# Modulation pairs moved into the merge, the output projection's second half tile by tile, and the first experts' rows gathered early

## The chip, the cores and the metric

The kernel runs on one core of a Trainium2 chip. The metric is the device time of one execution in microseconds (us); lower is better.

## The reference

Two layers of a hybrid trunk over 640 tokens (512 latent, 128 context tokens) of width 1024. What one layer computes, cut to what matters here:

```
sh1, sc1, gt1, sh2, sc2, gt2 = split(silu(cond) @ w_ada + b_ada, 6)   # two conditioning rows
h = rms_norm(x, norm1_g) * (1 + sc1) + sh1
parts = split_cols(h @ w_in)
y_a, y_b, y_c = short_conv(parts), gated_linear_attention(parts), window_attention(parts)
z = sigmoid(m_a) * (y_a @ w_branch[0]) + sigmoid(m_b) * (y_b @ w_branch[1]) + sigmoid(m_c) * (y_c @ w_branch[2])
x = x + gt1 * (z @ w_out)
h2 = rms_norm(x, norm2_g) * (1 + sc2) + sh2
x = x + gt2 * moe(h2)         # one of 4 groups, then 2 of its 4 experts; 16 experts of hidden width 256
```

After the second layer comes one more rms_norm. All of it is in fp32.

## The kernel before, in words

The tokens lie in five tiles of 128 (`TILES`; the last, `PT`, is the context). Products are made in three passes over operands split into a rounded high part and a low remainder. Five engine programs (`sync`, `gpsimd`, `scalar`, `vector`, `tensor`) run in parallel, each strictly in its written order, tied by semaphores.

**Weights.** Until the experts, weights come in units of at most 128 x 1024 in the order `ORDER`; `ITEMS` is that order with the modulation weights (`ada`, two 512 KB loads per k-step) and bias rows (`rows`) put in. SP issues the loads in that order into six slots (`raw`), and item i waits until the item six before it is free: a unit when GpSimd has split it (`split`, two operations into one of three rings `w_hi`, `w_lo`), an ada item when TensorE has used it, a rows item when VectorE has added it (`add_rows`). GpSimd splits a unit when the unit three before it is used.

**Modulation.** Six blocks of 1024 in three pairs; `ada_quad` is one of eight k-steps of a pair, four matmuls into a bank. `add_rows` makes the pair's row, ScalarE stores it to DRAM and loads it back to all partitions (`store_mod`, `load_mod`). Pair 0 (shift and scale of the first norm) is needed first; pair 1 has the first gate and the second shift, pair 2 the second scale and the second gate. In layer 0 pair 1's quads stand between the transposes of the normalised tiles (`B_BEFORE`), in layer 1 ahead of them; pair 2's stand in the merge, one in each n. The next layer's pair 0 is done between projection and experts, in two batches of four quads. In layer 0, SP issues the layer's small vectors (`load_small`) after the sixth item.

**Stages of a layer.** Norm and transposes of five tiles; the input projection and the three mixers; the merge, eight blocks n of 128 channels, each with TensorE's features mB, yB, mC, yC, then VectorE's products and the split of z; the output projection (`tokens`) in two halves of 512 columns, each as four units over all five tiles; VectorE's gated addition to x; after all tiles ScalarE's squares and one root, then VectorE's second norm tile by tile (two buffers, stored to DRAM as the experts' source), TensorE's transposes and router products, the routing on VectorE. Then the ranks of tokens within experts, sixteen one-hot matrices and matmuls that give each expert's 128 token indices (`sidx`); GpSimd gathers an expert's rows by them, from the first expert on when all sixteen are known; TensorE transposes the rows and runs the experts, with ScalarE and VectorE making the split weights, while SP loads twelve slots ahead. At the end GpSimd gathers each token's two expert rows, ScalarE weighs the first, VectorE adds them up and into x.

In layer 1 ScalarE issues the loads of the first norm's rows (`modB`, `modA`) once all expert weights are split, behind its weighing of the last tile, and makes the roots after that. The final norm takes its roots after the last tile and its gain from a load issued then.

## Time and profile before

| What | us |
|---|---|
| median of three runs (lowest, highest) | 2199.62 (2198.98, 2199.97) |
| profiled execution | 2205.33 |
| its span, first to last instruction | 2203.5 |
| TensorE busy | 1898.1 |
| VectorE busy | 1098.0 |
| ScalarE busy | 673.7 |
| GpSimd busy | 623.4 |

The median is the time to compare; the span belongs to the one profiled execution, and the rows further down are from it, in us from the span's start. PE is TensorE, DVE VectorE, ACT ScalarE, POOL GpSimd, SPq, ACTq and POOLq the queues on which an engine issues transfers; L1705 is line 1705 of the kernel. In a timeline a line gives start, length, engine, line, operation, output and inputs, count, and in brackets the idle time of the engine before it with what ended it. Granted clock 1.00 is TensorE at 2.4 GHz, 0.50 at 1.2 GHz.

### The profile page before, as it was taken

Reading aid. Unit: us, or ns where it says so; the run is one execution under the profiler, and the core shown is the slowest. Engines: PE = TensorE matmul, PEld = TensorE weight load, DVE = VectorE, ACT = ScalarE, POOL = GpSimd, SP = SyncE. Lnnn points to the kernel's source line nnn. Section 1 sums busy time; section 2 is a strip of 40 time slices with the busy share of each in tenths; the row PEclk is TensorE's granted clock in tenths of the full one; section 3 lists DMA queues with packets and bytes.
Section 4 is the critical chain, followed back from the end, with each engine's and each line's share of the span. In section 5 each row is a group of like instructions: output and inputs, shape, how many; then the busy total and the mean of one; then the engine's idle time right before and its main releaser. Section 6 shows DMA issues by size and latency. Waiting matters only on the chain.

```text
span 2203.5 us, 31294 instructions
## 1 busy us (share of the span) xinstructions
PE 1898.1 (86%) x11778; PEld 1658.1 (75%) x11778; DVE 1098.0 (50%) x1518; ACT 673.7 (31%) x962; POOL 623.4 (28%) x421
## 2 busy tenths in 40 slices
PE   2599999999999996599739999999999999739980
PEld 0399999888899884377518999988889997727760
DVE  0326666444232315688673367654432232358884
ACT  1133331243200002377532332224330000227772
POOL 0243333222355430000124333322224554000001
PEclk7799999999999996799959999999999999759995
DMA  8722222111345354799973222211114534159984
GB/s 269 233 72 59 54 64 55 45 51 51 92 118 146 105 194 163 258 377 375 320 271 98 55 63 63 61 46 45 51 57 120 155 105 182 67 184 344 377 297 172
DMA packets 304193, 325.92 MB, mean 148 GB/s; under 512 B 48400, under 2 KB 246160, under 8 KB 304064
## 3 DMA queue, kind: packets, MB, share of 16 engines
q1 hardware_dynamic: 271456, 237.39, 34.9%
q10 hardware_dynamic: 25120, 59.49, 7.3%
q0 software_dynamic: 7488, 27.27, 3.3%
q8 instruction: 87, 1.43, 0.3%
q14 instruction: 42, 0.34, 0.0%
HBM read 290.17 MB, written 33.91 MB: 147 GB/s over the span
## 4 chain that ended last, share of the span: by engine, by line
PE 73%; DVE 9%; ACT 6%; DMA 4%; issue 4%; DVEq 2%; SPq 1%; ACTq 1%; POOL 0%; PEldq 0%; POOLq 0%
PE ps L1705 44%; PE ps L1719 7%; PE ps L2122 5%; PE ps L1960 3%; ACT w_hi L1081 3%; DVE w_lo L1619 2%; PE ps L1807 2%; PE ps L2113 1%; PE ps L2077 1%; PE ps L1951 1%; DMA modA<-mod_scratch 1%; ACT yo L1098 1%; PE ps L1818 1%; DMA yg<-expert_scratch,pos 1%; PE ps L1828 1%
## 5 line engine op out<-in xcount | busy, mean ns | idle before, releaser
L696 POOL CAST w_hi<-raw 128x1024 fp32r<-128x1024 f32 (+2 forms) x182 | 173.0, 951 | 973.6 <-PE ps L1705 795.4
L1705 PE MATMUL ps<-hT_hi,w_hi 128*128 128x320 f32 (+1 forms) x1760 | 409.9, 314 | 3.8 <-DVE hT_lo L1171 3.8
L698 POOL TENSOR_TENSOR w_lo<-raw,w_hi 128x1024 fp32r<-128x1024 f32 (+2 forms) x182 | 401.0, 2203 | 28.4 <-issue 2.5
L1705 PE MATMUL ps<-hT_lo,w_hi 128*128 128x320 f32 (+1 forms) x1760 | 402.5, 310 | 0.0
L1705 PE MATMUL ps<-hT_hi,w_lo 128*128 128x320 f32 (+1 forms) x1760 | 402.2, 310 | 0.0
L1705 PEld LDWEIGHTS ps<-hT_hi,w_hi 128*128 128x128 f32 (+1 forms) x1760 | 292.7, 188 | 15.5 <-issue 7.6
L1705 PEld LDWEIGHTS ps<-hT_lo,w_hi 128*128 128x128 f32 (+1 forms) x1760 | 294.5, 187 | 1.1
L1705 PEld LDWEIGHTS ps<-hT_hi,w_lo 128*128 128x128 f32 (+1 forms) x1760 | 294.1, 187 | 1.1
L726 POOL DMA_INDIRECT xg<-h_scratch,sidx x32 | 30.2, 943 | 447.0 <-PE ps L2113 266.9
L2122 PE MATMUL ps<-w_hi,xT_hi 128*128 128x512 f32 x256 | 109.7, 429 | 40.0 <-DVE w_lo L1619 40.0
L1036 ACT ACTIVATE sg<-ps 128x640 f32<-128x640 f32 x32 | 22.6, 705 | 336.1 <-PE ps L1705 336.1
L1732 PE MATMUL ps<-raw,condT 128*2 128x512 f32 x384 | 65.8, 780 | 63.8 <-DMA raw<-in_w_ada 45.9
L1619 DVE TENSOR_TENSOR w_lo<-raw,w_hi 128x1024 fp32r<-128x1024 f32 x96 | 113.2, 1220 | 13.0 <-ACT w_hi L1081 11.5
L1619 DVE TENSOR_TENSOR w_lo<-raw_more,w_hi 128x1024 fp32r<-128x1024 f32 x96 | 113.3, 1220 | 10.9 <-ACT w_hi L1081 10.9
L1081 ACT CAST w_hi<-raw_more 128x1024 fp32r<-128x1024 f32 x96 | 97.6, 1048 | 31.1 <-PE ps L2122 21.9
L1081 ACT CAST w_hi<-raw 128x1024 fp32r<-128x1024 f32 x96 | 96.6, 1050 | 30.3 <-PE ps L2122 20.1
L2122 PE MATMUL ps<-w_lo,xT_hi 128*128 128x512 f32 x256 | 102.9, 402 | 0.0
L2122 PE MATMUL ps<-w_hi,xT_lo 128*128 128x512 f32 x256 | 102.5, 400 | 0.0
L2122 PEld LDWEIGHTS ps<-w_hi,xT_hi 128*128 128x128 f32 x256 | 49.6, 194 | 69.0 <-DVE w_lo L1619 60.3
L1705 PE MATMUL ps<-yT_hi,w_hi 128*128 128x320 f32 x384 | 91.9, 320 | 3.2 <-ACT sgA L960 3.2
L1705 PE MATMUL ps<-yT_lo,w_hi 128*128 128x320 f32 x384 | 87.4, 308 | 0.0
L1705 PE MATMUL ps<-yT_hi,w_lo 128*128 128x320 f32 x384 | 87.3, 308 | 0.0
(266 smaller groups left out, 3179.1 us busy)
## 6 DMA issues: line engine op xcount, KB each, us to landing
raw<-in_w_in SPq DMA_DIRECT2D x108, 512.0 KB, 4.1
raw<-in_w_ada SPq DMA_DIRECT2D x96, 512.0 KB, 5.8
raw_more<-in_w_exp_down SPq DMA_DIRECT2D x72, 256.0 KB, 6.8
raw<-in_w_exp_gate SPq DMA_DIRECT2D x68, 256.0 KB, 6.0
raw<-in_w_exp_up SPq DMA_DIRECT2D x68, 256.0 KB, 7.7
expert_scratch<-yo ACTq DMA_DIRECT2D x32, 512.0 KB, 6.1
...
```

The source lines that it names most:

```text
L696: nc.gpsimd.tensor_copy(w_hi[:, ring, 0:n], raw[:, slot, 0:n])
L698: nc.gpsimd.tensor_tensor(w_lo[:, ring, 0:n], raw[:, slot, 0:n], w_hi[:, ring, 0:n].bitcast(F32), ALU.subtract).then_inc(s_split, 1)
L726: nc.gpsimd.indirect_dma_start(out=xg[:, e % 2, :], out_offset=None, in_=h2_d, in_offset=bass.IndirectOffsetOnAxis(ap=sidx[:, e:e + 1].bit ...
L1036: A(in_two(sg[:, i, :]), two(merge_pair(n, 2 * i)), ACT.Sigmoid).then_inc(s_sig, 1)
L1081: nc.scalar.copy(w_hi[:, j % SPL, :], raw_slot(j % EXU)).then_inc(r_hi, 1)
L1619: V.tensor_tensor(w_lo[:, j % SPL, :], raw_slot(j % EXU), w_hi[:, j % SPL, :].bitcast(F32), ALU.subtract).then_inc(r_lo, 1)
L1705: ins = mm(ps[0:m, 2 * b + c, 0:HT], w[:, k * m:(k + 1) * m], act_pair[h][:, chunk0 + k, HT * c:HT * (c + 1)], start=(k == 0 and i == 0), ...
L1719: ins = mm(ps[:, bank(t), :], act_pair[h][:, k, t * P:(t + 1) * P], w[:, cols], start=(k == 0 and i == 0), stop=(k == KC - 1 and i == 2))
L1732: ins = mm(ps[32 * c:32 * c + 2, ada_bank(l, p), :], condT[:, k, :], rows_, start=(k == 0), stop=(k == KC - 1))
L1807: ins = mm(psf[:, 1536 * d + n * DV:1536 * d + (n + 1) * DV], zb[o:o + CHUNK, d, t * P:(t + 1) * P], v_sb[o:o + CHUNK, h, t, :], start=Tru ...
L1960: ins = mm(dst, v[:, kv * HD:(kv + 1) * HD], pT[:, b % 2, i * P:(i + 1) * P], start=(i == 0), stop=(i == len(vals) - 1))
L2122: ins = mm(ps[:, 4 + e % 2, :], (xT_hi, xT_lo)[h][:, e % 2, k, :], w[:, 512 * kk:512 * kk + 512], start=(k == 0 and q == 0), stop=(k == KC ...
```

## The change

- Pair 1's quads leave the layer's start. Pairs 1 and 2 are both done in the merge: a quad after mB and one after mC, pair 1 for n below 4, pair 2 from 4 on. Their bank numbers change; the added rows are made after n = 3 and n = 7, and pair 1's row is stored within n = 4.
- In layer 0 the small vectors are issued behind pair 0's weights and rows.
- The projection's second half runs tile by tile over four units that are all split before (a fourth ring, `w_more`, in the merge's buffers; the last two units change places). VectorE adds a tile, ScalarE makes its root, VectorE its norm; TensorE transposes a tile's norm behind the next tile's product, and its router product one tile later. The first four quads of the next layer's pair 0 come behind the last tile's product, the others behind the routing.
- Indices of experts 0 and 1 (`EARLY`) are taken after the third one-hot, into their own bank; GpSimd gathers those rows then. TensorE's experts start when all indices are known, as before.
- In layer 1 SP issues the loads of `modB` and `modA`, ahead of its unit loads. ScalarE makes each tile's root once that tile is added up; the final norm likewise, with a reciprocal for each tile.

The diff, cut to its core:

```diff
-ORDER += [("out", j) for j in range(8)]
+ORDER += [("out", j) for j in (0, 1, 2, 3, 4, 5, 7, 6)]
...
+def merge_quad(n, i):
+    return 1 + n // (KC // 2), 2 * (n % (KC // 2)) + i
...
-    items += ada_items(l, 1, range(KC)) + [("rows", l, 1)]
     for u, (what, n) in enumerate(ORDER):
         items.append(("unit", l, u))
-        if what == "mB":
-            items += ada_items(l, 2, [n])
-            if n == KC - 1:
-                items.append(("rows", l, 2))
+        if what in ("mB", "mC"):
+            p, k = merge_quad(n, what == "mC")
+            items += ada_items(l, p, [k])
+            if k == KC - 1:
+                items.append(("rows", l, p))
...
-B_BEFORE = ((3, 4, 5, 6, 7), (KC,) * TILES)
+EARLY = 2
...
+        mrow = at("mrow", [P, 512], F32, o_m + 8192)
+        w_more = at("w_more", [P, 2, 1024], F32R, o_m)
+        otmp = at("otmp", [P, 2, 512], F32, o_ht + 8192)
...
+        def ring_of(u):
+            return {UNITS - 2: SPL, UNITS - 1: (UNITS - 5) % SPL}.get(u, u % SPL)
...
+        def ring_before(u):
+            return UNITS - 5 if u == UNITS - 1 else u - SPL
...
-            return ((0 if l == 0 else 4), 2, 6)[p]
+            return ((0 if l == 0 else 7), 6, 7)[p]
...
+                    sp.wait_ge(r_lo, SET + EXU + done * ROUND_UNITS)
+                    hold(sp)
+                    for dst, b in ((modB, 0), (modA, 1)):
+                        for g in range(2):
+                            sp.dma_start(dst[:, g, :], mod_d[g:g + 1, b, :].broadcast_to([P, D])).then_inc(s_modl, 16)
...
-                    if i == RAW - 1:
+                    if i == (2 * KC if l == 0 else RAW - 1):
...
+                if ring_of(u) == SPL:
+                    pool.wait_ge(s_z, SET + (l + 1) * KC)
+                elif u >= SPL:
+                    pool.wait_ge(s_used, SET + l * UNITS + ring_before(u) + 1)
...
-                    pool.wait_ge(r_slots, SET + 2 * g + 2)
+                    pool.wait_ge(r_slots, SET + 3 * g + 1)
                     for e in range(NE):
+                        if e == EARLY:
+                            pool.wait_ge(r_slots, SET + 3 * g + 2)
...
+            def root(t, done_):
                 act.drain()
                 A(junk[:, :], x[:, t, :], ACT.Square, accum_out=ss[:, t:t + 1])
                 act.drain()
-                A(sd[:, t:t + 1], ss[:, t:t + 1], ACT.Sqrt, bias=eps, scale=1.0 / D).then_inc(s_sd, 1)
+                A(sd[:, t:t + 1], ss[:, t:t + 1], ACT.Sqrt, bias=eps, scale=1.0 / D).then_inc(done_, 1)
...
-                    act.wait_ge(r_lo, SET + EXU + before * ROUND_UNITS)
-                    load_mod(modB, 0, s_modl)
-                    load_mod(modA, 1, s_modl)
                     for t in range(TILES):
-                        first_root(l, t, before)
+                        wait_added(t, before)
+                        root(t, s_sd)
                     act.dma_start(x_d.rearrange("(t p) d -> p t d", p=P), x[:, :, :]).then_inc(s_xsav, 16)
...
+                        if n == KC // 2 and i == 0:
+                            store_mod(l, 1)
...
+                for t in range(TILES):
+                    act.wait_ge(s_x1, SET + l * 2 * TILES + TILES + t + 1)
+                    root(t, s_sd)
+                    if t:
+                        copy_h2(t - 1)
+                    act.wait_ge(s_h, SET + (l * 2 + 1) * TILES + t + 1)
+                    act.dma_start(h2_d[t * P:(t + 1) * P, :], hbuf[:, t % 2, :]).then_inc(s_h2s[t % 2], 16)
+                load_mod(gt, 5, s_gtl)
+                copy_h2(PT)
...
+            before = rounds_before(act, DEPTH)
             for t in range(TILES):
+                wait_added(t, before)
+                root(t, s_fsd)
...
+                    if n % (KC // 2) == KC // 2 - 1:
+                        add_rows(l, 1 + n // (KC // 2))
...
+                        V.tensor_tensor(otmp[:, t % 2, :], ps[:, 5 + t % 3 if hf else t, :], gt[:, gl(t), c0:c0 + 512], ALU.mult)
...
+                        if hf:
+                            dve.wait_ge(s_sd, SET + (l * 2 + 1) * TILES + t + 1)
+                            V.reciprocal(rstd[:, t:t + 1], sd[:, t:t + 1])
+                            dve.drain()
+                            if t == 0:
+                                dve.wait_ge(s_modl, SET + 16 * 8 * (l + 1))
+                            norm_tile(l, 1, t)
...
+                    def slots(e0, e1):
+                        dve.wait_ge(r_idx, SET + (done + r) * NE + e1)
+                        V.tensor_reduce(stok[:, e0:e1], ps[:, 4 if e1 <= EARLY else 5, 2 * e0:2 * e1].rearrange("p (e i) -> p e i", i=2), AX.X, ALU.add)
+                        dve.drain()
+                        V.tensor_copy(sidx[:, e0:e1], stok[:, e0:e1]).then_inc(r_slots, 1)
...
+                        if e == EARLY + 1:
+                            slots(0, EARLY)
...
+                dve.wait_ge(s_fsd, SET + t + 1)
+                V.reciprocal(rstd[:, t:t + 1], sd[:, t:t + 1])
+                dve.drain()
+                if t == 0:
+                    dve.wait_ge(s_fg, SET + 16)
...
+                if l and p == 0 and k == 0:
+                    pe.wait_ge(s_x1, SET + (l - 1) * 2 * TILES + TILES + 3)
...
-                    ada_quad(l, 2, n)
+                    ada_quad(l, *merge_quad(n, 0))
...
+                    ada_quad(l, *merge_quad(n, 1))
...
+                for j in range(4):
+                    tokens(l, "out", j, zT, lambda t: t, s_out_tile)
+                def out_tile(t):
+                    if t == 1:
                         pe.wait_ge(s_mrow, SET + l * ADA_PAIRS + 3)
-                    for j in range(4):
-                        tokens(l, "out", 4 * hf + j, zT, lambda t: (5 * hf + t) % 8, s_out_tile)
+                    if t >= 3:
+                        pe.wait_ge(s_x1, SET + l * 2 * TILES + TILES + t - 2)
+                    for i in range(4):
+                        u = UNITS - 4 + i
+                        if t == 0:
+                            pe.wait_ge(s_split, SET + l * UNITS + u + 1)
+                        j = ORDER[u][1] - 4
+                        for kk in range(2):
+                            for q, (w, h) in enumerate(passes(ring_of(u))):
+                                ins = mm(ps[:, 5 + t % 3, :], zT[h][:, 2 * j + kk, t * P:(t + 1) * P], w[:, 512 * kk:512 * kk + 512],
+                                         start=(i == 0 and kk == 0 and q == 0), stop=(i == 3 and kk == 1 and q == 2))
+                    if t < PT:
+                        ins.then_inc(s_out_tile, 1)
+                    else:
+                        ins.then_inc(s_used, 4)
+                def turn_h2(t):
+                    pe.wait_ge(s_h, SET + (l * 2 + 1) * TILES + t + 1)
+                    if t == 0:
+                        pe.wait_ge(s_x1, SET + l * 2 * TILES + TILES)
+                    if t >= 2:
+                        pe.wait_ge(s_h2T, SET + l * TILES + t - 1)
+                    for k in range(KC):
+                        ins = tr(psf[:, 1024 * (t % 2) + k * P:1024 * (t % 2) + (k + 1) * P], hbuf[:, t % 2, k * P:(k + 1) * P], ident)
+                    ins.then_inc(s_hps, 1)
+                def route(t):
+                    pe.wait_ge(s_h2T, SET + l * TILES + t + 1)
+                    for k in range(KC):
+                        ins = mm(ps[:, 4, t * 32:t * 32 + NG + NE], h2T[:, t % 2, k, :], w_rt[:, k, :], start=(k == 0), stop=(k == KC - 1))
+                    ins.then_inc(s_rl, 1)
+                for t in range(TILES):
+                    out_tile(t)
+                    if t >= 1:
+                        turn_h2(t - 1)
+                    if t >= 2:
+                        route(t - 2)
                 if l + 1 < DEPTH:
-                    pe.wait_ge(s_x1, SET + l * 2 * TILES + TILES)
                     for k in range(KC // 2):
                         ada_quad(l + 1, 0, k)
-                pe.wait_ge(s_x1, SET + (l + 1) * 2 * TILES)
-                for t in range(TILES + 1):
-                    if t < TILES:
-                        pe.wait_ge(s_h, SET + (l * 2 + 1) * TILES + t + 1)
-                        if t >= 2:
-                            pe.wait_ge(s_h2T, SET + l * TILES + t - 1)
-                        for k in range(KC):
-                            ins = tr(psf[:, 1024 * (t % 2) + k * P:1024 * (t % 2) + (k + 1) * P], hbuf[:, t % 2, k * P:(k + 1) * P], ident)
-                        ins.then_inc(s_hps, 1)
-                    if t >= 1:
-                        pe.wait_ge(s_h2T, SET + l * TILES + t)
-                        for k in range(KC):
-                            ins = mm(ps[:, 7, (t - 1) * 32:(t - 1) * 32 + NG + NE], h2T[:, (t - 1) % 2, k, :], w_rt[:, k, :], start=(k == 0), stop=(k == KC - 1))
-                        ins.then_inc(s_rl, 1)
+                route(PT - 1)
+                turn_h2(PT)
+                route(PT)
...
-                    pe.wait_ge(r_slots, SET + (done + r) * 2 + 1)
+                    pe.wait_ge(r_slots, SET + (done + r) * 3 + 2)
```

## Rows read from the trace of the kernel before

**Rows 1.** Stretches of the span, the merge and the expert stage of layer 0: us; busy us of each engine; granted clock, DMA share, GB/s.

```profile
595.00:768.00 173.00, 170.87 (x1168) 162.68 (x1160) 50.41 (x47) 10.95 (x16) 89.39 (x62) 1.00 0.44 124
...
900.00:1100.00 200.00, 165.36 (x768) 125.90 (x768) 151.02 (x160) 134.29 (x145) 17.79 (x20) 0.96 0.98 337
```

**Rows 2.** Chain of waits, pieces at both layers' starts: start us, us, what.

```profile
39.62 7.23 DMA raw<-in_w_ada
...
58.23 14.84 DMA modA<-mod_scratch
...
93.98 14.24 PE ps L1705 x96
...
1157.60 16.79 PE ps L1705 x96
```

**Rows 3.** Stretches of 5 us at the start of layer 0, columns as before.

```profile
25.00:30.00 5.00, 0.44 (x4) 0.00 (x0) 0.00 (x0) 4.17 (x7) 0.00 (x0) 0.50 0.53 27
```

**Rows 4.** Timeline of TensorE, one modulation k-step inside the merge.

```profile
594.56 1.04 PE L1732 MATMUL ps<-raw,condT 128*2 128x512 f32 x8
```

**Rows 5.** Line 611's DMA issues inside the merge: time to landing.

```profile
DMA to landing us min/median/max: 3.9/4.4/5.8
```

**Rows 6.** Timelines of GpSimd and VectorE in the merge of layer 0.

```profile
600.63 2.79 POOL L698 TENSOR_TENSOR w_lo<-raw,w_hi 128x1024 fp32r<-128x1024 f32 x1
...
676.83 0.82 DVE L1473 TENSOR_TENSOR sg<-sg,ps 128x640 f32<-128x640 f32 x1 [8.81 <-PE ps L1705]
...
681.28 0.82 DVE L1479 TENSOR_TENSOR zT_lo<-zacc,zT_hi 128x640 fp32r<-128x640 f32 x1
```

**Rows 7.** Timeline of TensorE, output projection's second half and what follows, layer 0.

```profile
799.12 0.50 PE L1719 MATMUL ps<-w_hi,zT_hi 128*128 128x512 f32 x1 [0.55 <-DVE x L1495]
...
826.79 2.76 PE L1732 MATMUL ps<-raw,condT 128*2 128x512 f32 x24
833.23 1.88 PE L1732 MATMUL ps<-raw,condT 128*2 128x512 f32 x8 [3.67 <-DMA raw<-in_w_ada]
...
842.33 1.90 PE L2077 MATMUL ps<-w_rt,h2T 128*128 128x20 f32 x16
```

**Rows 8.** Timeline of VectorE, the first half's last addition and the router logits.

```profile
804.49 0.69 DVE L1495 TENSOR_TENSOR x<-x,hbuf 128x512 f32<-128x512 f32 x1
...
867.81 0.26 DVE L1505 TENSOR_TENSOR lgt<-ps,b_rt 128x100 f32<-128x100 f32 x1 [13.41 <-PE ps L2077]
```

**Rows 9.** Timeline of ScalarE, roots tile by tile before layer 1.

```profile
1127.19 1.28 ACT L771 ACT_TABLE_LOAD   x1
...
1134.86 0.29 ACT L771 ACTIVATE small<-small,con 128x1 f32<-128x1 f32 x1
```

**Rows 10.** Timeline of all engines, from the one-hots to the first expert.

```profile
883.63 11.86 DVE L1594 TENSOR_TENSOR onehot<-con,rkm 128x640 bf16<-128x640 f32 x16 [1.88 <-issue]
...
898.46 1.11 POOL L726 DMA_INDIRECT xg<-h_scratch,sidx  x1 [88.47 <-issue]
...
905.65 1.97 PE L2113 MATMUL ps<-con,xg 128*128 128x128 f32 x8 [9.81 <-DMA xg<-h_scratch,sidx]
```

**Rows 11.** Timeline of all engines, the expert stage's end in both layers.

```profile
1094.91 0.94 POOL L736 DMA_INDIRECT yg<-expert_scratch,pos  x1 [43.91 <-DMA expert_scratch<-yo]
...
1135.10 2.04 DVE L1157 SCALAR_TENSOR_TENSOR hbuf<-x,small,modA 128x1024 f32<-128x1024 f32 x1 [4.22 <-DMA modA<-mod_scratch]
...
2158.84 0.94 POOL L736 DMA_INDIRECT yg<-expert_scratch,pos  x1 [44.28 <-DMA expert_scratch<-yo]
...
2184.53 1.23 DVE L1673 TENSOR_TENSOR x<-x,yg 128x1024 f32<-128x1024 f32 x1
```

**Rows 12.** Timeline of VectorE, the final norm.

```profile
2193.74 0.19 DVE L1678 RECIPROCAL small<-small 128x5 f32<-128x5 f32 x1 [7.98 <-ACT small L1139]
```

**Rows 13.** DMA issues by line: count, KB each, median us to landing.

```profile
raw<-in_w_out SPq DMA_DIRECT2D x16, 512.0 KB, 14.4
...
gt<-in_final_norm_g SPq DMA_DIRECT2D x1, 512.0 KB, 3.7
```

100 lines of the change are left out of this document (27 added, 73 removed).

## Prediction

> **What bounds the kernel now.** I read the stretches first, to cut the span into stages, then the chain of waits, then the timelines around each edited place. Two layers run the same stages. In the merge TensorE is busy 170.9 of 173 us at full clock, with the DMA engines at 0.44 [rows 1]; whatever is added to TensorE there costs its full length. In the expert stage DMA shows 0.98 and 337 GB/s [rows 1], but the chain there alternates between TensorE, ScalarE and VectorE and no transfer ends a wait. The other places hold TensorE's idle time: the start of layer 0, which is a chain of transfers (the last first-pair weights, then the modulation round trip with its 14.84 us load) [rows 2]; the stretch from the output projection to the first expert; the hand-over to layer 1; the final norm. The change moves work from these places into the merge, so the question is a balance.
>
> **A. Start of layer 0.** Two things go. The small loads stood between ada load 6 and 7 in SP's order, and from 25 to 30 us the DMA engines moved 27 GB/s [rows 3]; now they stand behind the 16 ada loads and rows. And the eight k-steps of pair 1 (16 loads of 512 KB) no longer follow, so the modulation load meets quiet queues. The last ada load landed at 46.85 (39.62 + 7.23) [rows 2]. Ten loads are 5.2 MB; at the 337 GB/s of the expert stage [rows 1] they need 15.6 us. Issued as slots come free from about 18 us, behind the x load, the last would land near 39: 8 us gained. From there the old chain took 26.2 us to 73.07 (58.23 + 14.84) [rows 2]. The load at its end moves 2 MB: 6.2 us at 337 GB/s, plus issue, so I take about 9 for 14.84, and the 8 KB store some 4 less without competition: 10 us gained. Against that: the quads no longer keep TensorE busy between the transposes. Layer 1 has no quads there already, and its first two features took 16.79 us where layer 0's took 14.24 [rows 2]: 2.6 us, and 1 us for a slower last transpose. GpSimd's first splits now fall under VectorE's norms; beside such splits a 1024-column VectorE operation took 2.04 us, alone 1.23 [rows 11]; over three of them 2.4 us. Net -12 us. Bounds: -6 (the tiny transfers, now behind, hold up the modulation load) to -19 (no losses).
>
> **B. Merge.** A quad occupies TensorE 1.04 us, 1.07 with its gap [rows 4]. Eight more per layer: +8.6, twice +17.1. They were hidden before (under transfers in layer 0, under the expert rows' return in layer 1); here they have no cover. Slots: each n has eight SP items instead of six, on six slots. The tightest are the yC and mB units issued when the mB quad frees its slots: yC is needed 11.7 us later, mB 15.3 (7.1 us for a wide feature by the 14.24 for two [rows 2], half for a narrow one). With landing in 4.4 us, at most 5.8 for a wide unit [rows 5], and a split of 2.79 plus 1.04 before it [rows 6], both arrive with 2 to 5 us to spare. One is late: the rows item of pair 1 sits in the slot of mC of n = 4, and is freed by VectorE's row addition after z of n = 3. In the trace z of an n ends 5.4 us after its last matmul (682.1 against 676.8) [rows 6]; plus 0.7 for the addition, 4.4 landing and 3.9 split gives 14.5 us, where TensorE wants the unit 11.7 us after. A stall of 3 us per layer, +6. Bounds 0 to +12 (the clock falls too). The rows of pair 2 now hold back only the fifth out unit, which has the whole first half (27.7 us) as cover; out units 2 and 3 come earlier than before. Total +23.
>
> **C. Second half of the projection, norm, routing.** Before: the second half starts at 799.12, ends at 826.8 [rows 7] and the logits are read at 867.81 [rows 8], 68.7 us. 120 matmuls in 27.7 us are 5.5 us a tile. New chain from start 0: TensorE does tiles 0 and 1 until 11.1. VectorE is still on the first half: it ended at 805.18, 6.1 us after the start [rows 8]. Then tile 0: multiply and add 1.5, ScalarE's root 1.6 plus one table load of 1.28 [rows 9], reciprocal, and the norm's two operations of some 1.25 (the 1.23 of [rows 11]): h of tile 0 at 14.5. TensorE waits 3.4 us and its clock may fall (I put 1.7). From there a tile costs TensorE 5.5 + 1.1 (eight transposes; 1.97 near half clock [rows 10]) + 1.9 (routing [rows 7]) = 8.5 us, VectorE 1.5 + 1.6 + 2.8 = 6, so TensorE sets the pace: route 2 ends near 42.5 to 43. Layer 0 then does four quads; three have data, the fourth waits for a slot's reload as now, where TensorE stood 3.67 us for it [rows 7]; ends near 50. Then route 3, transpose 4, ScalarE's copy and route 4: logits near 56.5, against 68.7: -12. Layer 1 has no quads and ends near 50 of its some 62: -11.5. The four units must be split: out 6 waits for out 3's use, 3.5 us of split against 4.2 us of matmuls ahead of it; covered. Its first-half wait on x (banks 5 + t mod 3) also goes, 0.5 us. Bounds each: -6 (VectorE and ScalarE set the pace, clock at half) to -15.
>
> A table rule could undo this. After its one table load the trace has a Sqrt and four Square-Sqrt pairs in 6.7 us, to 1135.15, with no second load [rows 9], 1.6 a pair; the alternation costs nothing. The Trainium skill (ScalarE: Activation LUTs, Table sets: the hidden batching unit) asks for calls to be batched by set and puts each switch at about 2.66 us. By the row my sum stands; by two switches a tile at the page's figure, an estimate, VectorE's chain of 6 us would be over 11 and C would bring nothing.
>
> **D. Early gather.** The first gather began at 898.46, and TensorE stood 9.81 us until 905.65 for its rows [rows 10]. Indices of experts 0 and 1 now come after three of sixteen one-hot steps of 0.74 us [rows 10], near 886.9: gather from 888, rows near 895. TensorE still waits for all indices, 0.5 us later than now, near 897.2. So 8.4 us are gained, and the wait for rows is gone. Next late: the first weights. They are issued from the same moment as the first one-hot, 883.7; four slots are 2.1 MB, 6.2 us at 337 GB/s, in time. -8.5 per layer, -17. Bounds -3 (weights set the start) to -9 each.
>
> **E. Hand-over to layer 1.** Without pair 1's 8 MB the returning rows have less competition. In layer 0, from the first gather's issue (1094.91) to the first norm (1135.10) took 40.2 us, because modA landed that late; at the end of layer 1, without other loads, x was complete 26.9 us after the first issue (2158.84 to 2185.76) [rows 11]. The modulation loads now go out on SP at about 1087, before the gathers, and cost ScalarE nothing. Against it the six unit loads (2.7 MB) and splits under VectorE: 3 us. Norm starts about 30 us after the first gather: -10. Bounds -5 to -14. ScalarE's roots run behind the row additions, as each waits for its own tile.
>
> **F. Final norm.** VectorE waited 7.98 us for all roots [rows 12]. Now it waits for the gain, issued after the last tile, 3.7 us to land [rows 13]; five separate reciprocals cost 1.1 us more. -3 (bounds -1 to -4).
>
> Sum: -12 + 23 - 23.5 - 17 - 10 - 3 = -42.5. The profiled execution took 2205.33 (span 2203.5, 1.8 around it), so 2163 for it; the median of the runs is 2199.62, 5.7 lower, so **2157**.
>
> **Rivals.**
> 1. The tail overlaps less: in C the pace is VectorE's and ScalarE's with TensorE at 1.2 GHz (it gives -6 instead of -12 each), and D is cut to -4 by weights. For it: C and D are chains over three engines with many waits. Against: each step was priced singly. 2157 + 11 + 9 = 2177.
> 2. Starts go better: A -19, E -14, no stall in B: 2157 - 7 - 4 - 6 = 2140. For it: quiet queues; against: the tiny transfers remain.
> 3. Slower: the merge becomes bound by slots. If yC and mB landed later than about 9.7 us after issue, each n would stall. It decides at 9.7 + 42.5/16 = 12.4 us: there the whole gain is eaten. At 14.4 us, the median of the out units, loaded in company with x and the modulation rows [rows 13], 16 stalls of 4.7 us give +75, 2232. For it: order on SP is strict and quads free two slots together. Against: 8.4 MB more over 181 us is 46 GB/s beside 124, under half of 337, and wide units land in 5.8 us at most [rows 1, 5].
> 4. Tables switch twice a tile: VectorE's chain becomes 6 + 2.6 = 8.6 us a tile, later roots outrun the additions; some +18, 2175. Against: one load in nine calls [rows 9].
> 5. Nothing measurable: A and E bring nothing, since transfers only change places, and stalls of B double. 2157 + 22 + 6 + rival 1 = 2205.
>
> **Chances.** Forecast 0.57 (its own range 2146 to 2169), rival 1 0.20, rival 2 0.13, rival 3 0.04, rival 4 0.02, rival 5 0.04. Leaving out the last of rival 2 and rivals 3 and 5, the range is 2138 to 2182. A measurement here tells 0.2 per cent (4.4 us) from no change. Faster: 0.57 + 0.20 + 0.13 + 0.02 and a little of rival 5, 0.93; same 0.03; slower 0.04.
>
> **What would show it.** A: first feature at about 82 instead of 93.98, at half clock for a few us. B: a merge of some 23.3 us per n instead of 22.3, with one wait of 2 to 5 us on GpSimd's split of mC at n = 4. C: from the second half's start to the logits 56 and 50 us, with a wait near tile 0's transposes. D: TensorE's first expert transposes no longer released by the gather. E: first norm of layer 1 about 30 us after the first return gather, modA not in the chain. F: VectorE's first final multiply released by the gain's load. Waits on split units in every n of the merge would make it wrong, as would a first expert released by weights.

## The result, and the profile after

The changed kernel takes 2183.15 us (median of 5 runs, 2180.98 to 2187.70) where the kernel before took 2198.98 (2193.20 to 2199.97): ratio 0.9935, 95% interval 0.9916 to 0.9953. In a second comparison it was 2183.46 against 2201.91, ratio 0.992 (0.9904 to 0.9937). It is faster by 16 to 18 us, less than one per cent, where 42.5 were forecast; 2183 lies just above the range's upper end, 2182. Its profiled execution took 2180.98 (span 2178.9).

To see where the time went, I cut each trace at the same marks: the first feature matmul of a layer, VectorE's first product in the merge, the first matmul of the output projection, the read of the logits, the first expert's first matmul, ScalarE's last copy of expert rows, and the end. The lengths between the marks, in us, worked out from the timelines' start times ("out": projection to logits; "rout": logits to the first expert; "exps": the experts; "hand" and "final": from the last copy of expert rows to the next layer's first feature or to the end; the rows after the first four belong to the experiments):

```
                    start mixers merge   out  rout  exps  hand  mixers merge   out  rout  exps final
before              93.98 505.44 169.82 98.57 43.30 178.11 68.38 508.93 169.83 93.18 42.02 182.65 49.29
before, 2nd trace   93.47 506.43 169.83 99.27 43.33 178.33 68.71 508.82 169.83 89.97 42.02 178.80 49.29
after               80.19 507.35 182.28 91.64 34.89 178.37 67.10 507.26 184.87 82.79 33.48 182.42 46.26
after, 2nd trace    80.33 509.03 183.23 91.28 34.68 178.37 67.21 507.43 182.30 84.83 33.49 182.79 45.33
handover_back       78.48 507.51 185.87 91.70 34.73 178.41 61.24 508.94 183.34 84.69 33.51 182.65 45.43
back_held           78.48 508.43 185.87 90.06 34.51 180.13 56.04 508.17 182.38 82.14 33.49 182.52 45.48
pair1_l1_start      78.61 508.63 183.31 90.61 34.52 182.29 75.28 508.97 169.83 85.04 33.51 178.75 45.35
pairs_back          80.39 506.78 169.83 89.18 34.86 180.46 67.18 507.36 169.83 84.73 33.53 178.23 45.84
early_undone        80.77 508.03 185.69 90.22 41.92 182.70 66.21 508.31 182.25 82.35 40.64 178.73 45.08
small_early         88.82 508.48 185.83 89.74 35.00 180.11 68.21 509.21 183.25 84.71 33.51 182.73 45.60
before_small_late   81.02 505.84 169.82 99.59 43.31 180.54 66.83 507.91 169.82 89.83 42.01 178.69 49.09
turns_late          78.25 506.94 186.05 88.49 34.76 180.37 68.02 507.09 184.84 77.19 33.61 180.75 45.44
rows_early          79.05 508.65 181.10 90.48 34.75 180.78 67.66 507.33 181.09 83.00 33.51 182.56 45.24
quads_spread        80.16 507.37 185.74 89.19 34.50 180.65 67.31 507.51 182.47 84.98 33.49 182.67 45.76
best                81.88 506.29 169.83 87.93 34.79 180.86 66.09 508.31 169.83 78.56 33.54 178.13 45.66
combined            79.20 507.57 181.15 85.40 34.48 182.45 55.67 508.39 181.32 77.99 33.47 180.74 45.55
combined_l1         77.94 507.21 181.41 85.17 34.50 182.33 66.06 508.23 171.82 76.53 33.48 178.48 45.79
```

By the means of both traces of each kernel, the parts of the prediction came to: A -13.5 (forecast -12), B +26.7 (+23), C -15.2 (-23.5), D -17.1 (-17), E -1.4 (-10), F -3.5 (-3). Together -24 against -42.5. The spans' means differ by 21.2 us (2200.8 and 2179.6), since stages that the change doesn't touch came out 2.8 us longer, and the timed medians by 16 to 18.

Stretches of the changed kernel, the merges of both layers, columns as in [rows 1]. The merge is longer at the same full clock, with more GB/s, and TensorE still busy 97 to 98 per cent:

```profile
584.00:768.00 184.00, 179.56 (x1224) 163.22 (x1222) 50.04 (x48) 10.56 (x15) 91.80 (x64) 1.00 0.55 170
1648.00:1832.00 184.00, 178.62 (x1207) 162.27 (x1205) 56.20 (x48) 10.56 (x15) 90.74 (x64) 0.99 0.55 168
```

**Merge, step n = 4 of layer 1.** Timelines of VectorE, SyncE, GpSimd and TensorE. VectorE adds pair 1's rows, only then SyncE can load the weight mC of n = 4 into that slot; GpSimd waits 6.11 us for it and TensorE 1.98 for GpSimd's split. This step took 27.2 us where the others took 23.45 (22.29 before):

```profile
1735.58 0.68 DVE L1208 TENSOR_TENSOR mrow<-ps,raw 98x512 f32<-98x512 f32 x1
1736.28 0.38 SPq L633 DMA_DIRECT2D raw<-in_w_in  x1
1741.08 1.04 POOL L725 CAST w_hi<-raw 128x1024 fp32r<-128x1024 f32 x1 [6.11 <-DMA raw<-in_w_in]
1744.77 0.53 PE L1739 MATMUL ps<-hT_hi,w_hi 128*128 128x320 f32 x2 [1.98 <-POOL w_lo L727]
```

**Merge, its end in layer 0.** Timeline of VectorE before, then timelines of GpSimd, VectorE and TensorE after. VectorE's last cast of z, 0.49 us before, takes 2.47 beside one of GpSimd's splits, and the projection waits for it 5.35 us instead of 3.37; layer 1 shows the same 2.47 and 5.35:

```profile
767.79 0.49 DVE L1477 CAST zT_hi<-zacc 128x640 fp32r<-128x640 f32 x1
```

```profile
765.78 2.73 POOL L727 TENSOR_TENSOR w_lo<-raw,w_hi 128x1024 fp32r<-128x1024 f32 x1
766.39 2.47 DVE L1503 CAST zT_hi<-zacc 128x640 fp32r<-128x640 f32 x1
769.82 0.80 PE L1753 MATMUL ps<-w_hi,zT_hi 128*128 128x512 f32 x1 [5.35 <-DVE zT_lo L1505]
```

**Second half of the projection, layer 0.** Timelines of TensorE, ScalarE and VectorE; they answer to [rows 7, 8]. A turn is TensorE's eight transposes of a normed tile, a routing its router product. TensorE waits 3.80 us for the first normed tile, and the matmuls behind that wait take 0.63 instead of 0.39 us. The fourth quad waits 3.72 us for a slot's load; behind it a routing takes 3.60 us, twice what it took before the wait, and the logits come at 861.46:

```profile
810.28 1.28 ACT L791 ACT_TABLE_LOAD   x1
814.79 1.97 PE L2114 MATMUL ps<-con,hbuf 128*128 128x128 f32 x8 [3.80 <-DVE hbuf L1187]
817.41 0.63 PE L2099 MATMUL ps<-w_lo,zT_hi 128*128 128x512 f32 x1
817.60 0.30 ACT L791 ACTIVATE small<-small,con 128x1 f32<-128x1 f32 x1
833.09 1.86 PE L2121 MATMUL ps<-w_rt,h2T 128*128 128x20 f32 x16
849.52 1.89 PE L1769 MATMUL ps<-raw,condT 128*2 128x512 f32 x8 [3.72 <-DMA raw<-in_w_ada]
851.34 3.60 PE L2121 MATMUL ps<-w_rt,h2T 128*128 128x20 f32 x16
857.82 3.60 PE L2121 MATMUL ps<-w_rt,h2T 128*128 128x20 f32 x16 [1.10 <-ACT h2T L1078]
861.46 0.26 DVE L1532 TENSOR_TENSOR lgt<-ps,b_rt 128x100 f32<-128x100 f32 x1 [14.90 <-PE ps L2121]
```

Two stretches, the row of tiles and what stands behind the fourth quad, columns as in [rows 1]: TensorE's granted clock is 1.00 in the first and 0.50 in the second.

```profile
823.00:846.00 23.00, 22.80 (x150) 18.19 (x148) 11.61 (x15) 7.04 (x12) 0.00 (x0) 1.00 0.15 53
850.00:862.00 12.00, 10.90 (x52) 8.58 (x48) 0.44 (x2) 2.29 (x2) 0.00 (x0) 0.50 0.92 355
```

**First gather.** Timelines of VectorE, GpSimd and TensorE; they answer to [rows 10]. The gather leaves at 881.31, among the one-hots, and TensorE's turn of its rows is released by VectorE's last slots, no more by a transfer:

```profile
880.12 0.17 DVE L1622 CAST sidx<-stok 128x2 int32<-128x2 f32 x1
881.31 1.43 POOL L757 DMA_INDIRECT xg<-h_scratch,sidx  x1 [77.52 <-issue]
890.92 1.94 PE L2169 MATMUL ps<-con,xg 128*128 128x128 f32 x8 [0.73 <-DVE sidx L1622]
```

**Hand-over to layer 1.** A piece of the chain of waits before; then, after, SyncE's timeline, a piece of the chain of waits and timelines of GpSimd and VectorE; they answer to [rows 11]. The modulation loads and the first units go out from 1072.82 to 1088, just ahead of and over the store of the last expert rows. That store takes 7.79 us, where the chain of waits before has 3.66 (first fence). GpSimd's splits then run while VectorE adds the returned rows, and VectorE's operations of 1.23 us take up to 3.22:

```profile
1090.26 3.66 DMA expert_scratch<-yo
```

```profile
1072.82 0.81 SPq L645 DMA_DIRECT2D modB<-mod_scratch  x2
1073.67 0.99 SPq L645 DMA_DIRECT2D modA<-mod_scratch  x2
...
1080.14 5.14 SPq L633 DMA_DIRECT2D raw<-in_w_in  x3
...
1075.76 7.79 DMA expert_scratch<-yo
...
1084.62 0.94 POOL L768 DMA_INDIRECT yg<-expert_scratch,pos  x1 [48.15 <-issue]
...
1111.81 3.14 POOL L727 TENSOR_TENSOR w_lo<-raw,w_hi 128x1024 fp32r<-128x1024 f32 x1
...
1112.82 3.22 DVE L1704 TENSOR_TENSOR yg<-yg,gt 128x1024 f32<-128x1024 f32 x1
...
1118.59 2.71 DVE L1185 SCALAR_TENSOR_TENSOR hbuf<-x,small,modA 128x1024 f32<-128x1024 f32 x1
```

**Final norm.** Timelines of SyncE and VectorE; the second answers to [rows 12]. The roots are there, the gain's load is now waited for, as said:

```profile
2165.10 0.33 SPq L703 DMA_DIRECT2D gt<-in_final_norm_g  x1
...
2168.83 1.28 DVE L1716 SCALAR_TENSOR_TENSOR x<-x,small,gt 128x1024 f32<-128x1024 f32 x1 [3.50 <-DMA gt<-in_final_norm_g]
```

### The profile page after: what moved, and what is told of

Same layout as the page of the kernel before. It is cut to its first block, busy times and chain, and to the rows that moved or that the text cites. A ratio compares the mean times of both kernels' runs of the same rounds, so it can differ in the third digit from the quotient of the medians.

```text
span 2178.9 us, 31324 instructions
## 1 busy us (share of the span) xinstructions
PE 1892.1 (87%) x11778; PEld 1653.2 (76%) x11778; DVE 1116.9 (51%) x1533; ACT 676.4 (31%) x974; POOL 626.5 (29%) x421
## 4 chain that ended last, share of the span: by engine, by line
PE 71%; DVE 9%; ACT 6%; issue 6%; DMA 3%; DVEq 2%; ACTq 1%; POOL 1%; POOLq 0%; SPq 0%; PEldq 0%
PE ps L1739 42%; PE ps L2178 5%; PE ps L1753 5%; ACT w_hi L1111 3%; PE ps L1989 3%; DVE w_lo L1652 2%; PE ps L1837 2%; PE ps L1769 2%; PE ps L2099 2%; DMA raw<-in_w_ada 2%; PE ps L2169 1%; ACT yo L1128 1%; PE ps L1980 1%; PE ps L1848 1%; PE ps L1858 1%
## 5 line engine op out<-in xcount | busy, mean ns | idle before, releaser
L725 POOL CAST w_hi<-raw 128x1024 fp32r<-128x1024 f32 (+2 forms) x180 | 178.6, 992 | 957.0 <-PE ps L1739 670.5
L727 POOL TENSOR_TENSOR w_lo<-raw,w_hi 128x1024 fp32r<-128x1024 f32 (+2 forms) x180 | 390.6, 2170 | 37.6 <-issue 12.4
L2178 PE MATMUL ps<-w_hi,xT_hi 128*128 128x512 f32 x256 | 109.5, 428 | 40.2 <-DVE w_lo L1652 40.2
L1652 DVE TENSOR_TENSOR w_lo<-raw,w_hi 128x1024 fp32r<-128x1024 f32 x96 | 113.1, 1219 | 13.1 <-ACT w_hi L1111 11.5
L1499 DVE TENSOR_TENSOR sg<-sg,ps 128x640 f32<-128x640 f32 x16 | 13.1, 822 | 156.2 <-PE ps L1739 156.2
L1792 PE MATMUL ps<-con,hbuf 128*128 128x128 f32 x80 | 19.7, 426 | 83.4 <-DVE hbuf L1187 83.4
L1739 PEld LDWEIGHTS ps<-yT_hi,w_hi 128*128 128x128 f32 x384 | 62.7, 188 | 34.8 <-ACT sg L1057 25.9
```

The source lines that it names most:

```text
L725: nc.gpsimd.tensor_copy(hi[:, 0:n], raw[:, slot, 0:n])
L727: nc.gpsimd.tensor_tensor(lo[:, 0:n], raw[:, slot, 0:n], hi[:, 0:n].bitcast(F32), ALU.subtract).then_inc(s_split, 1)
L1652: V.tensor_tensor(w_lo[:, j % SPL, :], raw_slot(j % EXU), w_hi[:, j % SPL, :].bitcast(F32), ALU.subtract).then_inc(r_lo, 1)
L1739: ins = mm(ps[0:m, 2 * b + c, 0:HT], w[:, k * m:(k + 1) * m], act_pair[h][:, chunk0 + k, HT * c:HT * (c + 1)], start=(k == 0 and i == 0), ...
L2178: ins = mm(ps[:, 4 + e % 2, :], (xT_hi, xT_lo)[h][:, e % 2, k, :], w[:, 512 * kk:512 * kk + 512], start=(k == 0 and q == 0), stop=(k == KC ...
```

## The experiments

Theory after these traces: E was given back by the loads that the change puts ahead of the expert rows, and by GpSimd beside VectorE; C was mis-sized by what the clock does behind each wait; B is paid at full length. Rivals: each of the prediction's terms was right and the traces misled; or the small gain is one execution's. Ratios are to the kernel before, with their 95% intervals. The expectations of after_again, handover_back and pair1_l1_start count merge and hand-over between wider marks, some 4 and 8 us more than the table.

**after_again and before_again: both kernels once more, unchanged.**

> The changed kernel once more, unchanged, for a second set of times and a second trace. Theory: the gain seen is real and steady, ratio to the kernel before 0.992 to 0.995, and each stage repeats to about 1 us (merge of layer 0 186 us, of layer 1 188 us, hand-over from the last expert to the first feature of layer 1 75 us). Rival: a part of what the first trace of after showed was that execution's own (then a stage differs by 3 us or more, the slow stores and the slowed VectorE operations of the hand-over above all).

> The kernel before once more, for a second trace of it. Theory: the prediction's terms were read from an execution that took 2205 us, 6 us above the kernel's median; a second trace is then shorter by some 5 us, and the difference sits in stages where transfers end a wait (the start of layer 0, the hand-over between the layers, the store of the normed rows), not in the merge. Rival: the stages repeat to 1 us each, and only the way a profiled execution runs lies above the timed ones.

Measured: ratio 0.992 (0.9904 to 0.9937); before's second trace took 2199.92. The stages that the change touches repeat within 1 us, save the merge (1 and 2.6 us, the step n = 4) and the out stage of layer 1 (2 us after, 3.2 us before). So the gain is real, the hand-over's 67 us too: neither one execution nor one trace made them, and both rivals fall. My guess on before's 6 us above its median was wrong in its places: they lie in layer 1's out stage (3.2) and its experts (3.9), not in a start.

**handover_back: the modulation loads of layer 1 back on ScalarE.**

```
- sp.wait_ge(r_lo, SET + EXU + done * ROUND_UNITS)   # then modB, modA on SP
  for i, item in enumerate(ITEMS[l]):
+     elif l: sp.wait_ge(r_lo, SET + done * ROUND_UNITS + i + 1)
...
+ act.wait_ge(r_lo, SET + EXU + before * ROUND_UNITS)
+ load_mod(modB, 0, s_modl); load_mod(modA, 1, s_modl)
```

> The changed kernel with one part undone: the loads of modB and modA of layer 1 go back to ScalarE's queue, and SyncE's first six loads wait one by one as before. Theory: this part bought only 1 to 2 us, since the loads sent ahead of the last expert rows' store and GpSimd's early splits give back the wait for modA; so 2184 to 2187 us, with 74 to 77 us between the last expert's work and the first feature. Rival (the forecast's term): it bought 10 us and the shortfall lies elsewhere; so 2191 to 2195 us and 84 us there.

Measured: 2177.48 us, ratio 0.9894 (0.9876 to 0.9912); hand-over 61.24 instead of 67.1 us. Both expectations missed: this part of the change costs 6 us. The edit undoes two things at once, the place of the modulation loads and the wait ahead of the units; they were not tried apart. Timelines of SyncE, ScalarE, GpSimd and VectorE in this kernel:

```profile
1054.97 3.18 SPq L615 DMA_DIRECT2D raw<-in_w_in  x1
1058.28 5.16 SPq L633 DMA_DIRECT2D raw<-in_w_in  x3
...
1077.74 0.34 ACTq L1128 DMA_DIRECT2D expert_scratch<-yo  x1
...
1081.72 0.94 POOL L763 DMA_INDIRECT yg<-expert_scratch,pos  x1 [43.25 <-issue]
...
1110.21 3.21 DVE L1702 TENSOR_TENSOR yg<-yg,gt 128x1024 f32<-128x1024 f32 x1
```

The units are loaded from 1055 on, some 20 us before the expert stage ends, as their slots come free; the change's one wait for all of the last twelve splits (r_lo), put ahead of the modulation loads, had pushed them to 1074.7 to 1088. From the store's issue to the first gather it is 3.98 us here (1077.74 to 1081.72), 8.86 in the changed kernel (1075.76 to 1084.62).

**back_held: the same, with GpSimd's splits of layer 1 held.**

```
+ pool.wait_ge(s_h, SET + l * 2 * TILES + TILES)   # l = 1, before its first split
```

> The kernel of handover_back (61.2 us from the last expert rows' copy to the first feature of layer 1) with GpSimd's splits of layer 1 held until the last first norm is written. Theory: its splits beside VectorE stretch seven of its full-width operations from 1.23 us to 1.9 to 3.2 us, 7 to 8 us in all, and nothing needs the splits before the last turn; so 53 to 55 us there and 2169 to 2172 us. Rival: the first feature then waits for its splits (2 us for the first unit, 3.5 us for the second) and VectorE's stretched operations stood behind the landings of the gathers; so 60 to 63 us there and 2177 us.

Measured: 2169.96 us, ratio 0.9868 (0.9847 to 0.9888); hand-over 56.04, 5.2 us less than in handover_back. VectorE's row additions all take 1.23 to 1.28 us, as its timeline shows; the theory holds, its size was 2 us smaller than the lengthened operations summed to:

```profile
1104.41 1.23 DVE L1705 TENSOR_TENSOR x<-x,yg 128x1024 f32<-128x1024 f32 x1
...
1106.91 1.23 DVE L1703 TENSOR_TENSOR yg<-yg,gt 128x1024 f32<-128x1024 f32 x1
```

In the changed kernel's rows the two engines seem to take turns: VectorE's operation of 1112.82 ends at 1116.04, 1.09 us behind the end of GpSimd's subtraction beside it (1111.81 + 3.14), so most of its 3.22 us may be waiting. The Trainium skill (SBUF — State Buffer, Who interferes with whom) says that a VectorE instruction with both inputs in SBUF contends with a GpSimd instruction that reads SBUF, since they share a port pair. The pair of rows at 1111.81 and 1112.82, against 1.23 without a neighbour, agrees.

**pair1_l1_start and pairs_back: the merge's second pair back at the layer's start, in layer 1 alone, and in both layers with the hand-over undone.**

```
+ AT_START = (1,)          # pairs_back: (0, 1), with handover_back's edit
  def layer_items(l):
+     if l in AT_START: items += ada_items(l, 1, range(KC)) + [("rows", l, 1)]
...
  for t in range(TILES):
+     while l in AT_START and quads < B_BEFORE[l][t]: ada_quad(l, 1, quads); quads += 1
```

> The changed kernel with the second modulation pair of layer 1 alone put back at that layer's start (its eight quads ahead of the turns, its rows behind them, the loads ahead of the layer's first units); layer 0 keeps two pairs in the merge. Theory: in the merge a quad is paid at its full length, at the start of layer 1 it stands behind TensorE's wait for the first norm and costs little; the merge of layer 1 falls from 188.7 to about 176 us and the start grows by 0 to 6 us: 2170 to 2178 us. Rival: the sixteen loads at the start delay the first units' loads and the gathers by as much as the merge gains: 2181 to 2187 us.

> The changed kernel with the merge's second pair and the hand-over undone in both layers: pair 1 of each layer is again at the layer's start, with the quads between the turns as in the kernel before, one quad per step of the merge, and the loads of modB and modA on ScalarE's queue. What stays of the change is the second half tile by tile, the early gather and the final norm. Theory: of the change these three parts alone gain (about 14, 17 and 4 us), and the pair that was moved into the merge pays back at the start of layer 0 (14 us) and at the hand-over what it costs in the two merges (13 us each) and no more; start 94 us, merges 169.8 us, hand-over 67 to 69 us: 2163 to 2170 us, faster than the changed kernel. Rival (the forecast's terms): the pair's move was worth 12 at the start of layer 0 and, with the hand-over, 10 at that of layer 1, against 23 in the merges, so nothing: 2182 to 2186 us.

Measured: pair1_l1_start 2179.49 us, ratio 0.9904 (0.9887 to 0.992), between the two expectations; the merge of layer 1 falls by 12.5 to 15 us to 169.83, its start grows by 8. Those 8 us are not the price of the pair alone. The first norm starts 28.6 us after the first gather, earlier than in the changed kernel (34.0), but then TensorE stands 18.07 us for the fourth quad's weights: SyncE issues layer 1's small loads from 1080.37 to 1107.66, between the sixth and the seventh of the pair's sixteen loads. Timelines of SyncE and TensorE:

```profile
1080.93 8.90 SPq L598 DMA_DIRECT2D b_gate<-in_gla_b_gate  x2
...
1113.38 1.89 PE L1783 MATMUL ps<-raw,condT 128*2 128x512 f32 x8 [18.07 <-DMA raw<-in_w_ada]
```

Layer 1's small loads behind its pair were not tried.

pairs_back 2153.53 us, ratio 0.9795 (0.9773 to 0.9818), 10 us under the theory: both merges are at 169.83, the hand-over is at 67.18, but the start of layer 0, expected at 94, stays at 80.39. So the pair's move cannot be what shortened that start. The edit leaves the small loads in their new place, which the expectation did not count; small_early and before_small_late try that. From handover_back (ratio 0.9894) pairs_back differs by the pair's place alone, which is therefore worth 22 to 24 us against the change.

**early_undone: one slot count for all gathers.**

```
- if e == EARLY + 1: slots(0, EARLY)
...
+ slots(0, EARLY)
  slots(EARLY, NE)
```

> The changed kernel with the early gather undone: GpSimd waits for all slots, and VectorE reads the first two experts' slots with the others behind the last one-hot. Theory (the forecast's term): the gather's transfer, the turn and the casts lie behind the sixteen one-hots again, 42 to 43.5 us instead of 33.5 to 34.9 from the logits to the first expert's matmuls, 8.5 us in each layer: 2198 to 2202 us. Rival: the first expert's weights, not its rows, end that wait, and no more than 3 us per layer come back: 2183 to 2189 us.

Measured: 2198.20 us, ratio 1.0001 (0.9984 to 1.0018); logits to first expert 41.92 and 40.64 us, 7.1 us more than with the early gather in each layer. In this reverse form D is worth 1.4 us a layer less than forecast; the weights' rival falls.

**small_early and before_small_late: the place of the small loads alone.** In the changed kernel back to where they were, and the other way round in the kernel before:

```
- if i == (2 * KC if l == 0 else RAW - 1):
+ if i == RAW - 1:
      load_small(l)
```

> The changed kernel with one line undone: the fifteen small loads of layer 0 (gate biases, convolution weights, routing weights) go out behind SyncE's sixth load again, in the middle of pair 0's sixteen loads, instead of behind its rows. Theory: those small loads hold SyncE's queue for 18.8 us in the trace of before, so the late half of pair 0 is late, and their place, not the second pair's, made the 13 us at the start; the first feature comes at 92 to 95 us again and the kernel takes 2194 to 2198 us. Rival (the forecast's step): pair 1's absence made it, the start stays at 80 to 82 us and the time at 2183 to 2185 us.

> The kernel before with that one line of the change alone: the small loads of layer 0 behind the rows of pair 0, pair 1 still at the start of each layer. Theory: the start falls from 94 to 80 or 81 us and nothing else moves: 2184 to 2188 us against 2199. Rival: pair 1's loads, behind the small ones now, come later and are waited for in its turn: 88 to 94 us and 2192 to 2199 us.

Measured: small_early 2191.59 us, ratio 0.9961 (0.9943 to 0.9979), start 88.82; before_small_late 2186.65 us, ratio 0.9947 (0.9931 to 0.9963), start 81.02. One moved line in the kernel before gives 12.7 of the 13.5 us; the timeline has eleven small loads on SyncE's queue, not fifteen. In small_early the start falls short of the 92 to 95 us expected, so with the small loads early the pair's absence does help, by 5 us. SyncE's timelines, before and then after, show why: behind the sixth load two issues of a 2 KB bias hold the queue for 10.13 us, and the seventh to sixteenth load of pair 0 wait behind 18.8 us of such issues:

```profile
6.32 3.21 SPq L552 DMA_DIRECT2D raw<-in_w_ada  x6
9.57 0.44 SPq L566 DMA_DIRECT2D g_norm<-in_gla_norm_g  x1
10.05 10.13 SPq L568 DMA_DIRECT2D b_gate<-in_gla_b_gate  x2
20.22 4.97 SPq L571 DMA_DIRECT2D conv_w<-in_conv_w  x3
...
28.36 11.70 SPq L552 DMA_DIRECT2D raw<-in_w_ada  x10
```

```profile
6.31 26.70 SPq L574 DMA_DIRECT2D raw<-in_w_ada  x16
...
37.59 1.08 SPq L590 DMA_DIRECT2D b_gate<-in_gla_b_gate  x2
...
37.98 1.66 PE ps L1769 x8
...
45.51 8.70 DMA modA<-mod_scratch
```

The last two lines are from the changed kernel's chain of waits and answer to [rows 2]: the last quad starts at 37.98, and modA lands at 54.2 instead of 73.07. In before_small_late the chain of waits reads

```profile
37.88 1.93 PE ps L1732 x8
...
46.34 13.76 DMA modA<-mod_scratch
60.13 1.28 DVE hbuf L1157
```

The last quad comes as early. Pair 1's loads still stretch modA's, 13.76 us against 8.70, and the first norm starts 5.9 us later than in the changed kernel (60.13 against 54.24). But from there to the first feature it is 20.9 us with the pair at the start (to 81.02) and 25.9 without (54.24 to 80.19): in the changed kernel GpSimd's first splits fall under VectorE's norms, and TensorE's turns, with no quads between them, take 1.97 us each instead of the 1.09 of before's last three. By the four combinations the start is 93.5 to 94.0 us (small loads early, pair 1 at the start), 88.8 (early, pair in the merge), 80.4 to 81.9 (late, at the start) and 77.9 to 80.8 (late, in the merge). With the small loads late, the pair's move is worth 1 to 2 us.

**turns_late: each turn one tile later.**

```
  for t in range(TILES):
      out_tile(t)
-     if t >= 1: turn_h2(t - 1)
-     if t >= 2: route(t - 2)
+     if t >= 2: turn_h2(t - 2)
+     if t >= 3: route(t - 3)
+ turn_h2(PT - 1); route(PT - 2)
```

> The changed kernel with one order changed in the second half of the output projection: the turn of the normed tile t stands behind the projection of tile t+2 instead of t+1, its routing one tile later too. Theory: TensorE stands 3.8 us before the first turn, and the fall of its granted clock behind that costs some 2.4 us more; with tile 2 ahead of the turn both go, about 6 us from each layer's 84.8 and 91.3 us between projection and logits: 2170 to 2174 us. Rival: the work put back (a turn and a routing) is only pushed behind the last tile, where VectorE's last norm no longer covers it; then the two stretches stay within 1 to 2 us and so does the time, 2181 to 2184 us.

Measured: 2167.26 us, ratio 0.9853 (0.9834 to 0.9873); out stages 88.49 and 77.19, so 3 and 6.6 us gained. In layer 1, without quads behind the tiles, TensorE's timeline shows the first turn at 1.04 us, full clock, with no wait ahead of it:

```profile
1882.04 1.04 PE L2114 MATMUL ps<-con,hbuf 128*128 128x128 f32 x8
...
1908.37 3.60 PE L2121 MATMUL ps<-w_rt,h2T 128*128 128x20 f32 x16 [1.10 <-ACT h2T L1078]
```

The theory holds in full in layer 1 and by half in layer 0. The median fell by 16 us and the traced span by 7 to 8.5 (2171.8). The trace is that of the slowest run, 2173.64 us, while the other four took 2166.57 to 2167.93; where these gained the further 6 us no trace shows.

**rows_early: the pair's rows added between the halves of a merge step.**

```
  V.tensor_tensor(zacc[:, :], zacc[:, :], zA[:, :], ALU.add).then_inc(s_zAu, 1)
+ if n % (KC // 2) == KC // 2 - 1: add_rows(l, 1 + n // (KC // 2))
...
- if n % (KC // 2) == KC // 2 - 1: add_rows(l, 1 + n // (KC // 2))
```

> The changed kernel with VectorE's adding of a pair's rows in the merge placed between the two halves of the step instead of behind its last operation, so that the slot which those rows hold comes free earlier. Theory: the step behind the pair's end (24.6 to 27.2 us where the others take 23.45) is long because a weight's load waits for that slot; it falls to 23.45, 1 to 4 us per layer, and the others stay: 2178 to 2181 us. Rival: the load is late for another reason (the transfers share the queue), and the step stays over 24.5 us: 2182 to 2184 us.

Measured: 2178.17 us, ratio 0.9903 (0.9885 to 0.9922); both merges 181.1 us, where the changed kernel had 182.3 to 184.9. The slot held by the rows made the stall of n = 4, 1 to 4 us per layer; every step now takes 23.45 us.

**quads_spread: the next layer's quads at other places in the tail.**

```
  for t in range(TILES):
...
+     if l + 1 < DEPTH and t == PT - 1:
+         for k in range(3): ada_quad(l + 1, 0, k)
- for k in range(KC // 2): ada_quad(l + 1, 0, k)
+ for k in range(3, 6): ada_quad(l + 1, 0, k)
  route(PT - 1); turn_h2(PT); route(PT)
- for k in range(KC // 2, KC): ada_quad(l + 1, 0, k)
+ for k in range(6, KC): ada_quad(l + 1, 0, k)
```

> The changed kernel with the eight quads of layer 1's first pair placed otherwise in the tail of layer 0: three behind tile 3 of the second half (TensorE at work there), three behind tile 4, two behind the last routing, instead of four and four. Theory: the fourth quad now waits 3.7 us for a slot's load while the last turn and routing stand behind it, and the fall of the clock doubles what follows; spread out, they cost 2.8 us in the row of tiles and nothing behind it: 91.3 us between projection and logits becomes 86 to 87, and 2178 to 2179 us. Rival: each quad costs its time wherever it stands, 91 us and 2183 us.

Measured: 2184.87 us, ratio 0.9936 (0.9916 to 0.9956); out stage 89.19 instead of 91.3 to 91.6. The waits for slots fell to 0.94 and 1.51 us and the long routings mostly went, but the quads themselves moved into the row of tiles: 2 us gained of 5 expected, and nothing measurable in the whole. The rival is nearer.

**combined, combined_l1 and best.** combined has handover_back, the held splits, rows_early and turns_late; combined_l1 also has layer 1's pair at its start; best is pairs_back with the held splits and turns_late.

> The changed kernel with four of the edits tried: the hand-over undone, GpSimd's splits of layer 1 held until the last first norm, the rows of a pair added between the halves of a merge step, the turns one tile later. Theory: the four act in different stages and add up (6, 7, 4 and 10 us by their own traces): 2155 to 2160 us. Rival: they overlap, since what comes earlier waits for the same transfers: 2163 to 2168 us.

> The same four edits and pair 1 of layer 1 back at that layer's start (layer 0 keeps two pairs in its merge). Theory: layer 1's merge falls from 181 to 170 us, and its start grows from 56 us by 4 to 7 us, since the sixteen loads stand ahead of the units: 2150 to 2155 us, 4 to 7 us under the kernel with the four edits. Rival: with the splits held, the units behind those sixteen loads come too late and the start grows by 11 us or more: 2156 to 2162 us.

> The kernel of pairs_back (no second pair in the merge, the hand-over as before) with the two edits that gained elsewhere: GpSimd's splits of layer 1 held until the last first norm, the turns of the second half one tile later. Theory: 4 to 6 us at the hand-over and 3 and 7 us in the two second halves: 2138 to 2143 us. Rival: with pair 1's sixteen loads ahead of the units, the held splits are then waited for, as layer 1's start of 66 us in the run with the four edits and pair 1 at the start hints, and only the turns gain: 2144 to 2148 us.

Measured: combined 2155.43 us, ratio 0.9809 (0.9783 to 0.9835): the four add up, 11.5 us in the hand-over, 3.9 in the merges and 11.9 in the out stages. combined_l1 2155.26, ratio 0.9804 (0.9778 to 0.983): the merge of layer 1 gains 9.5 us and the hand-over loses 10.4, so by its stages the rival came nearer, though the time lies at the theory's upper end. best 2143.54 us, ratio 0.9742 (0.9719 to 0.9766), 40 us under the changed kernel; its hand-over is 66.09 us, 1 us under pairs_back, so the held splits brought little there, as the rival said, and the out stages gain 1.3 and 6.2.

## Why the prediction was wrong, step by step

**A** had nearly the right size, 13.5 us for 12, and so had its terms; what failed is which of the two edits they come from. The early end of pair 0's loads, put at 8 us, is worth 9.1 (the last quad at 37.88 instead of 46.99) and comes from the small loads' place alone. The 10 us for a modulation load that "meets quiet queues" were put down to pair 1's absence, and that step failed. Of the 9.6 us measured 4.5 come from the moved small loads too (before_small_late: the store takes 1.96 us instead of 5.36, the load 13.76 instead of 14.84), 5 from the pair (13.76 to 8.70), and those 5 are given back by the very losses that the prediction listed against them (6 us forecast, 5 measured). So the line of small loads makes 12.7 us of A, the pair's move 1 to 2.

**B** held in its steps: all but one took 23.45 us, 23.3 forecast, and the one wait at n = 4 came where it was named and for the reason named. It was sized at 3 us per layer and cost 1.1 to 3.8; rows_early takes it away. What was missed is 2 us at the end of each merge: the prediction noted that "out units 2 and 3 come earlier than before" and put it at nothing, but in the changed kernel one of GpSimd's splits now falls beside VectorE's last cast, and the projection waits 5.35 us instead of 3.37. pairs_back shows the term's weight for the change: +26.7 us in the merges buys 1 to 2 us at layer 0's start and 6 at the hand-over (67.18 against 61.24). The balance that the prediction set out to strike had the wrong sign for the pair's move alone.

**C** failed in its last part, "three have data, the fourth waits for a slot's reload as now ...: logits near 56.5". The wait of 3.72 us came, but the prediction let what stands behind it run at full clock. There the granted clock was 0.50 and both the last routings took 3.60 us instead of 1.86: 62.6 us from the second half's start (798.89) to the logits. Layer 1, which "ends near 50", took 52.9 and 55.8 us in the two traces; its last routing is again one of 3.60. The first turn's wait (3.4 forecast, 3.80) and the pace of a tile (8.5 forecast, 8.16) were right, and turns_late shows that the first wait and what follows it can be had back, in full in layer 1 and by half in layer 0. In layer 1 the out stage gained 7.8 us on the means of the traces, -11.5 forecast; 2.6 us of that gap lie in the second traces (the stage 3.2 us shorter before, 2.0 longer after), and the first traces alone give 10.4. The table rule's rival did not come: in the projection too the first root has one table load of 1.28 us and the next root's Sqrt takes 0.30 without one. The Trainium skill (ScalarE: Activation LUTs, What ACT_TABLE_LOAD costs) gives its price for every switch to a different set; with no second load there was nothing to pay here.

**D** and **F** held: 8.5 us a layer forecast, 8.4 to 8.6 in the traces, 7.1 by undoing; the final norm 3.5.

**E** is the term with the wrong sign for what the change edits. "The modulation loads now go out on SP at about 1087, before the gathers, and cost ScalarE nothing": they go out at that place, 1.9 us ahead of the last copy of expert rows (1072.82 and 1074.72), but what they do to the store of those rows was put at nothing. They run beside it, and so do the six units, which the one wait ahead of the modulation loads, for all splits of the expert stage, holds back until then. From the last copy to the first gather it is 9.9 us instead of 5.7; from the first gather to the first norm 34.0, where 40.2 were and 30 forecast. handover_back gains 5.9 us by undoing it. The other half is GpSimd's splits beside VectorE's additions, put at 3 us together with the unit loads and worth 5.2 (back_held, where 27.2 us are left from gather to norm). Of the gain of 7.3 us that is left in handover_back (68.5 to 61.24) pairs_back gives 5.9 back, so most of it comes from pair 1's absence, as the first sentence of E said.

Between the forecast's -42.5 and the -24 of these stages stand E with 8.6, C with 8.3 and B with 3.7 us, less 1.5 in A and small change. The other 6 to 8 us are the 2.8 in untouched stages and the distance between traced and timed executions. In time the nearest case was rival 1 (2177), but by luck: the lower clock that it named was there behind the waits, yet TensorE still set the pace of the tiles, D was not cut, and it said nothing of E.
